# Moving one channel tile of a 31-tap convolution from TensorE to ScalarE and GpSimd, and reordering the weight stream around it

## What was changed

Tile 2 of the convolution is now computed by ScalarE (the product of every tap) and GpSimd (the sums), through a ring of three buffers, from the fourth turn of the `pw1` loop on. VectorE has tiles 0, 1, 3 and 4, and TensorE tiles 5 to 7, one bank for each, with 12 blocks per tap instead of 16; the order of the features in `pw1` and the taps is changed to suit. The sums for `shift` are made before the convolution on TensorE, and it is spread after tap 3 instead of tap 13. The stream carries the first four tiles of `pw2` ahead of the modulations C and N, so their halves are made in the `pw1` loop (two of the low halves on GpSimd), and two bites of N lie within the convolution.

```diff
-CONV_DVE = (0, 1, 2, 3)
+CONV_DVE = (0, 1, 3, 4)
+CONV_SIDE = 2
+CONV_PE = 5
+NPE = 8 - CONV_PE
+DVE_TAPS = {0: 31, 1: 31, 3: 31, 4: 31}
...
-    mod("C")
-    run([("conv_w_pw2", (0,), m * 128) for m in range(8)], FIRST, then=["N"])
+    run([("conv_w_pw2", (0,), m * 128) for m in range(8)], FIRST, then=["C", "N"])
...
+        scratch(1.02, tp=[5, 6, 7], part=[4])
+        scratch(1.06, ct=[5, 6, 7])
...
+            if s in (tile_turn["pw1", 15] + 3, tile_turn["pw1", 15] + 4):
+                return True
...
+            bank("norm", ("stat", "cs"), ("root", "cs"))
+            w.wait_ge(*on("cv", 0))
+            quarters("cs", Y[:, 0:512], 512, True, False, ("zsum", "cs"))
+            w.wait_ge(*on("cv", 1))
+            quarters("cs", Y[:, 512:1024], 512, False, True, ("sums", "cs"))
             w.wait_ge(*on("pad"))
-            for ct in range(4):
-                w.wait_ge(*on("u", 4 + ct))
             for i_ in range(CONVW + 1):
...
-                for ct in range(4):
+                for ct in range(NPE):
+                    if i_ == 0:
+                        w.wait_ge(*on("u", CONV_PE + ct))
                     for r in range(4):
                         rows = slice(32 * r, 32 * r + 32)
-                        src = U[rows, 4 + ct, :, i_:i_ + T] if i_ < CONVW else two(slots.at("shift")[rows, :])
-                        i = e.matmul(two(got[r][32 * ct:32 * ct + 32, :]), dg[rows, ct, q, :], src, start=i_ == 0, stop=i_ == CONVW)
...
+                        to = 32 * ((r + ct) % 4)
+                        src = U[rows, CONV_PE + ct, :, i_:i_ + T] if i_ < CONVW else two(slots.at("shift")[rows, :])
+                        i = e.matmul(two(got[ct][to:to + 32, :]), dg[rows, ct, q, :], src, start=i_ == 0, stop=i_ == CONVW)
...
+                if i_ == 24:
+                    feed("N")
                 if i_ % 3 == 2 and i_ < 30:
                     bite(1)
...
-                if i_ == 8:
-                    bank("norm", ("stat", "cs"), ("root", "cs"))
...
-                if i_ == 13:
+                if i_ == 3:
                     w.wait_ge(*on("root", "cs"))
                     widen("cs", 512, ("shift",), ring="norm")
...
-            bite(2)
...
+            def side_taps(n):
+                for k, i in side[:n]:
+                    wt = vec("conv_w_dw", i * 8 + k)
+                    w.wait_ge(*on("u", k))
+                    u = U[:, k, :, i:i + T]
+                    if k == CONV_SIDE and i == 0:
+                        e.activation(two(Y[:, k * 512:(k + 1) * 512]), u, ACT.Identity, bias=vec("conv_b_dw", k), scale=wt).then_inc(
+                            sig("act_tap", ("side", k, i)), 1)
...
+                    else:
+                        t = buf(1.02, "tp", ("tp", k, i), ("added", k, i))
+                        e.activation(two(t), u, ACT.Copy, scale=wt).then_inc(sig("act_tap", ("side", k, i)), 1)
+                del side[:n]
+
             for j in range(8):
                 hi_to(("pw1", 2 * j))
+                if j > 2:
+                    side_taps(3)
...
-            hi_to(("pw1", 15), 1)
             row(1, "C")
-            hi_to(("pw1", 15), 4)
...
-            lo_to(("pw1", 15), 2)
             mod_add("C")
...
-            lo_to(("pw1", 15), 4)
...
+            def side_adds(n):
+                for k, i in side[:n]:
+                    first = 0 if k == CONV_SIDE else DVE_TAPS[k]
+                    if i > first:
...
+                        e.tensor_tensor(y, y, slots.at(("tp", k, i)), ALU.add).then_inc(sig("pool_tap", *points), 1)
+                del side[:n]
+
+            for c in range(3):
+                diagonals(c)
+            for j in range(8):
+                lo_to(("pw1", 2 * j))
+                if j > 2:
+                    side_adds(3)
+                lo_to(("pw1", 2 * j + 1))
+                if j > 2:
+                    side_adds(3)
```

More of the change, by code:

```diff
@@ L292, in overlay @@
             return got
-        U, DG = overlay(("U", [128, 8, 2, 286], F32), ("DG", [128, 3, 4, CHUNK, 32], F32))
+        U, DG = overlay(("U", [128, 8, 2, 286], F32), ("DG", [128, 3, NPE, CHUNK, 32], F32))
         HID = [overlay((f"hid_h{l}", [128, 4096], F32R), (f"hid_l{l}", [128, 4096], F32R)) for l in range(2)]
@@ L326, in build @@
         slots.place(-1, "norm", "bank", [2, 3], [b[:, :] for b in banks[2:4]])
-        slots.place(-1, "conv", "bank", range(4, 8), [b[:, :] for b in banks[4:8]])
+        slots.place(-1, "conv", "bank", range(5, 8), [b[:, :] for b in banks[5:8]])
         slots.place(0, "dg", "dg", range(3), [DG[:, i, :, :, :] for i in range(3)])
@@ L744, in tensor @@
             part[0] = -1
-            got = [bank("conv", ("conv", r), ("fin", 4 + r)) for r in range(4)]
+            got = [bank("conv", ("conv", ct), ("fin", CONV_PE + ct)) for ct in range(NPE)]
             def norm_sums(k, first, last):
@@ L760, in tensor @@
                 dg = DG[:, c % 3, :, :, :]
-                for ct in range(4):
+                for ct in range(NPE):
+                    if i_ == 0:
+                        w.wait_ge(*on("u", CONV_PE + ct))
                     for r in range(4):
                         rows = slice(32 * r, 32 * r + 32)
-                        src = U[rows, 4 + ct, :, i_:i_ + T] if i_ < CONVW else two(slots.at("shift")[rows, :])
-                        i = e.matmul(two(got[r][32 * ct:32 * ct + 32, :]), dg[rows, ct, q, :], src, start=i_ == 0, stop=i_ == CONVW)
[L766 to L769, removed]
+                        to = 32 * ((r + ct) % 4)
+                        src = U[rows, CONV_PE + ct, :, i_:i_ + T] if i_ < CONVW else two(slots.at("shift")[rows, :])
+                        i = e.matmul(two(got[ct][to:to + 32, :]), dg[rows, ct, q, :], src, start=i_ == 0, stop=i_ == CONVW)
+                    if i_ == CONVW:
+                        i.then_inc(sig("pe_conv", ("conv", ct), *([("dgused", c)] if ct == NPE - 1 else [])), 1)
+                    elif q == CHUNK - 1 and ct == NPE - 1:
+                        i.then_inc(sig("pe_conv", ("dgused", c)), 1)
+                if i_ == 24:
+                    feed("N")
                 if i_ % 3 == 2 and i_ < 30:
@@ L787, in tensor @@
                     norm_sums(1, False, False)
-            feed("N")
-            norm_sums(2, False, False)
-            norm_sums(3, False, False)
+            for k in range(2, CONV_PE):
+                norm_sums(k, False, False)
             bite(1)
-            for k in range(4, 8):
+            for k in range(CONV_PE, 8):
                 norm_sums(k, False, k == 7)
@@ L1341, in scalar @@
             w.wait_ge(*rest_in)
+            side = [(CONV_SIDE, i) for i in range(CONVW)] + [(k, i) for k in CONV_DVE for i in range(DVE_TAPS[k], CONVW)]
+            def side_taps(n):
[6 more added lines that the diff above has]
+                            sig("act_tap", ("side", k, i)), 1)
+                    elif i == DVE_TAPS.get(k):
+                        t = buf(1.02, "part", ("part", k), ("cv", k))
+                        e.activation(two(t), u, ACT.Copy, scale=wt).then_inc(sig("act_tap", ("side", k, i)), 1)
+                    else:
+                        t = buf(1.02, "tp", ("tp", k, i), ("added", k, i))
+                        e.activation(two(t), u, ACT.Copy, scale=wt).then_inc(sig("act_tap", ("side", k, i)), 1)
+                del side[:n]
             for j in range(8):
                 hi_to(("pw1", 2 * j))
+                if j > 2:
+                    side_taps(3)
                 t = buf(1, "s", ("sg", j), ("ev", "pw1", 2 * j + 1))
@@ L1353, in conv_square @@
                 w.wait_ge(*on("fin", k))
-                e.activation(t, Y[:, k * 512:(k + 1) * 512], ACT.Square).then_inc(sig("act_sq", ("sq", "cv", k)), 1)
+                i = e.activation(t, Y[:, k * 512:(k + 1) * 512], ACT.Square)
+                i.then_inc(sig("act_sq", ("sq", "cv", k)), 1)
             preload(ACT.Sqrt)
@@ L1360, in scalar @@
                 sig("act_root", ("root", "cs"), ("rec", "cs")), 1)
-            t = buf(1, "s", "shift", ("conv", 3), ("fin", 3))
+            t = buf(1, "s", "shift", ("conv", NPE - 1), ("fin", 4), ("fin", CONV_SIDE))
             w.wait_ge(*on("spread", "cs"))
             e.activation(t, slots.at(("spread", "cs")), ACT.Copy).then_inc(sig("act_ev", ("shift",)), 1)
+            side_taps(len(side))
             conv_square(0)
             conv_square(1)
-            hi_to(("pw1", 15), 1)
             row(1, "C")
-            hi_to(("pw1", 15), 4)
             for k in range(2, 8):
@@ L2132, in vector @@
             w.wait_ge(*on("pad"))
-            taps = [(k, i) for pair in (CONV_DVE[c:c + 2] for c in range(0, len(CONV_DVE), 2)) for i in range(CONVW) for k in pair]
+            taps = [(k, i) for pair in (CONV_DVE[c:c + 2] for c in range(0, len(CONV_DVE), 2)) for i in range(CONVW) for k in pair
+                    if i < DVE_TAPS[k]]
             def tap(n=1):
@@ L2172, in vector @@
             tap(len(taps))
-            shift(2)
```

(54 more changed lines are left out.)

## The program it belongs to

```python
hx = rmsnorm(x, norm_g[i, 0]) * (1.0 + sc_x) + sh_x      # and the same for ctx
# conv_module(h):
#   h @ conv_w_pw1 + b_pw1 -> a, g ; u = a * sigmoid(g)
#   depthwise convolution over time, 31 taps, + conv_b_dw
#   layer norm over the features (conv_ln_g, conv_ln_b), silu
#   @ conv_w_pw2 + b_pw2
x = x + g_x * rmsnorm(yx, norm_g[i, 1])
```

## The kernel as it stood

| | |
|---|---|
| median of 3 runs | 1971.02 us (1968.39 to 1978.04) |
| span of the profiled execution | 1969.0 us |
| PE busy | 1889.2 us (96%) |
| DVE busy | 1201.8 us (61%) |
| ACT busy | 953.6 us (48%) |
| POOL busy | 542.5 us (28%) |
| chain that ended last | PE 82%, DVE 10%, ACT 5%, DMA 2% |

### One profiled run, no edit

The page is one execution under the profiler, slowest core; times in us unless marked ns, Lnnn a source line. Parts: engine busy times, 40 slices in busy tenths (PEclk is TensorE's granted clock), DMA queues, the critical chain, the costliest instruction groups (busy, mean ns, idle before and its releaser), DMA issues.

```text
span 1969.0 us, 36121 instructions
## 1 busy us (share of the span) xinstructions
PE 1889.2 (96%) x14718; PEld 1668.6 (85%) x14718; DVE 1201.8 (61%) x2440; ACT 953.6 (48%) x1709; POOL 542.5 (28%) x685
## 2 busy tenths in 40 slices
PE   6999999999998989999998999999999999999998
PEld 4855778888886857899987989999999899989997
DVE  4989763233338575655579675685648876567473
ACT  4314532232224477544456474565555556456464
POOL 1320010000001533000021222747373322374736
PEclk9999999999999999899999999999999999999999
DMA  9335442222224254655544444455554544545551
GB/s 358 128 108 206 151 150 96 97 97 97 97 97 171 86 193 175 211 182 182 183 160 175 142 136 160 165 168 172 194 182 152 174 148 133 168 150 178 187 178 59
DMA packets 84548, 307.24 MB, mean 156 GB/s; under 512 B 9376, under 2 KB 10656, under 8 KB 84128
## 3 DMA queue, kind: packets, MB, share of 16 engines
q1 hardware_dynamic: 84384, 304.94, 45.4%
HBM read 303.86 MB, written 1.05 MB: 155 GB/s over the span
## 4 chain that ended last, share of the span: by engine, by line
PE 82%; DVE 10%; ACT 5%; DMA 2%; issue 1%; SPq 0%; POOL 0%; DVEq 0%; ACTq 0%
PE pb L540 18%; PE pb L542 18%; PE pb L541 18%; PE pb L513 7%; PE pb L514 6%; PE pb L519 6%; DVE wlo L1897 2%; DMA raw<-wstream 2%; ACT whi L1237 1%; PE pb L591 1%; DVE Y L2146 1%; PE pb L765 1%; PE pb L924 1%; PE pb L1108 1%; PE pb L1121 1%
## 5 line engine op out<-in xcount | busy, mean ns | idle before, releaser
L540 PE MATMUL pb<-Hh,whi 128*128 128x256 f32 (+1 forms) x2304 | 701.8, 305 | 1.8 <-DVE SM L2480 1.6
L542 PE MATMUL pb<-Hh,wlo 128*128 128x256 f32 (+1 forms) x2304 | 694.6, 301 | 0.0
L541 PE MATMUL pb<-Hl,whi 128*128 128x256 f32 (+1 forms) x2304 | 694.6, 301 | 0.0
L1237 ACT ACTIVATE whi<-raw 128x1024 fp32r<-128x1024 f32 x468 | 489.3, 1054 | 318.1 <-PE pb L542 171.2
L2855 POOL TENSOR_TENSOR wlo<-raw,whi 128x256 fp32r<-128x256 f32 x576 | 434.9, 790 | 734.9 <-ACT whi L1237 733.9
L1897 DVE TENSOR_TENSOR wlo<-raw,whi 128x1024 fp32r<-128x1024 f32 x324 | 421.2, 1305 | 344.1 <-ACT whi L1237 343.7
L540 PEld LDWEIGHTS pb<-Hh,whi 128*128 128x128 f32 x2304 | 441.9, 192 | 22.9 <-DVE SM L2480 2.5
L541 PEld LDWEIGHTS pb<-Hl,whi 128*128 128x128 f32 x2304 | 442.2, 192 | 15.0
L542 PEld LDWEIGHTS pb<-Hh,wlo 128*128 128x128 f32 x2304 | 442.0, 192 | 15.0
L513 PE MATMUL pb<-Hh,whi 128*128 128x256 f32 (+1 forms) x528 | 161.2, 327 | 4.6 <-ACT Hh L1311 3.2
L514 PE MATMUL pb<-Hh,wlo 128*128 128x256 f32 (+1 forms) x528 | 158.8, 322 | 0.0
(11 more groups left out here) (333 smaller groups left out, 2952.6 us busy)
## 6 DMA issues: line engine op xcount, KB each, us to landing
raw<-wstream SPq DMA_DIRECT2D x572, 512.0 KB, 3.5
X<-xin SPq DMA_DIRECT2D x2, 1024.0 KB, 7.7
out<-X SPq DMA_DIRECT2D x8, 128.0 KB, 1.8
CON<-consts SPq DMA_DIRECT2D x1, 926.0 KB, 8.6
VEC<-vecs SPq DMA_DIRECT2D x1, 662.0 KB, 9.5
CON<-consts SPq DMA_DIRECT2D x1, 147.0 KB, 3.8
VEC<-vecs SPq DMA_DIRECT2D x1, 88.0 KB, 2.0
```

What stands on the lines that cost most here:

```text
L540: e.matmul(dst, hi, xh, start=k == 0, stop=False)
L541: e.matmul(dst, hi, xl, start=False, stop=False)
L542: i = e.matmul(dst, lo, xh, start=False, stop=k == kt - 1)
L1237: e.activation(whi[:, s % NPIECE, :], raw[:, p % NRAW, :], ACT.Copy).then_inc(sig("act_hi", ("hi", p)), 1)
```

## Timing with the edit

The kernel now needs 1.3% more time.

The changed kernel takes 1997.82 us (median of 5 runs, 1996.62 to 2003.07), the kernel before in the same comparison 1973.7 us: ratio 1.0132, 95% interval 1.0113 to 1.0151. It is slower by 1.3%. The span of the profiled execution is 1995.1 us against 1969.0 us.

The account below looks back on a forecast made before the run. VectorE's last 58 taps and TensorE's 31 convolution steps bound 121 to 184 us side by side; 6 us from an earlier last eviction plus 3 from the late bite make 9, perhaps 1 more: 1961.5 us, range 1956 to 1968.

Parts of the forecast that it names:

- keep its four tiles: VectorE in the convolution: still four tiles, so its saving is only the wait for the shift, about 5 us.
- may stretch beside it, by up to 0.07 us each: VectorE's taps beside GpSimd's sums: 0.735 us each in the first 62 against 0.666 in the later 58.
- the sum of 9 us: Path to `pw2`: 6 us from the earlier last eviction plus 3 from the late bite, perhaps 1 more.
- The strongest way to the other side: ScalarE, held by GpSimd through three buffers, delivers late; TensorE starves in `pw1` for 20 us: 1982 us; slower 0.08.
- The late bite: Modulation bite that `pw2` waits on until 184.1 us: about 3 us of wait and product leave the path.
- VectorE's wait of 4.97 us for the shift: VectorE stands still until the shift arrives; this wait is its saving, about 5 us.
- The last eviction: End of TensorE's convolution tiles: last eviction near 166 us, 6 us earlier.
- TensorE's steps: Convolution steps losing 4 of 16 blocks: 0.95 us by estimate instead of 1.1, 5 us less.
- the two bites of N that came in: Bites of N coming into TensorE's convolution: 2 us more.
- The low halves of `pw2`: Two low halves moving ahead of VectorE's wait: they take up to 2 of the about 5 us saved.

Follow-up runs that it names:

- the early shift alone: Kernel before with only the shift sums ahead of the convolution, spread after tap 3, evictions bank by bank; no side tile: 1969.38 us, ratio 0.998 (0.9967 to 0.9993).

## Looking back

### Why the prediction was wrong

It said 1961.5 us (1956 to 1968), with 0.08 for slower; the kernel took 1997.82 us.

**The main cause: GpSimd's sums hold VectorE's taps back, one for one.** The forecast had VectorE keep its four tiles and, in the sum, its time for them. In the changed kernel 58 taps of the `pw1` loop took 71.5 us, before 57 took 42.2; six taps beside sums took 1.70 us each, free of them 0.67. The five turns of the loop that hold the sums, from VectorE's eviction of the `U` of tile 2 to that of the last `U`, took 85.5 us, before 54.4. With the sums cut to one column, and nothing else changed, they took 57.7 us and the kernel 1971.49 us, ratio 1.0005 to before. With ScalarE's products cut instead they took 85.5 us and the kernel 1994.79 us. With half of the sums wide they took 71.9 us and the kernel 1985.23 us.

**The step that failed was the cost of the sums to VectorE, which the sum left out and the text put too low.** The prediction knew that taps ran slower beside GpSimd, and wrote that they "may stretch beside it, by up to 0.07 us each", some 4 us for the 58 taps of the loop; the sum of 9 us had no term for it. The 0.07 was the excess of the loop spread over all taps: 0.735 against 0.666 us. But in the loop before GpSimd was busy for only 9.4 of 53 us, with 8 instructions of 256 columns from 68 us on. The right divisor was GpSimd's instructions: 57 taps took 42.2 us where the free rate of 0.666 gives 38.0, so 4.2 us for 8, 0.53 us for 256 columns, by estimate about 1.05 us for the 512 of a sum and 30 us for the 29 sums of the loop. Cutting them to one column gave 27.8 us back, 0.96 us each. All numbers for the estimate stood in the profile before.

**The wrong side effect was named as the danger.** The strongest way to the other side was ScalarE held by GpSimd through three buffers, TensorE starving for 20 us and 1982 us. TensorE did starve, but behind VectorE: it waited 8.6 us for VectorE's low halves and 17.3 us for its taps. ScalarE did wait for GpSimd (17.4 us), but no wait of TensorE or VectorE in the loop ends on ScalarE.

**The gain behind the loop was sized at 9 us; 5.4 came.** The parts of it:
- The late bite was put at 3 us. From the start of the first Hh, the normalized tile that `pw2` multiplies, to `pw2` there are 0.8 us, before 3.9, so this was right, and VectorE's wait of 4.97 us for the shift is gone as forecast. From the first eviction to Hh another 0.8 us were won.
- The last eviction was to come 6 us earlier. From the last `U` to the first eviction there are 47.4 us, before 48.9: 1.5 us. TensorE's steps were put at 0.95 us with 12 blocks instead of 16. Three steps took 3.14 us against 3.34, so 1.05 against 1.11 us each. Taking a quarter of the blocks saved 0.07 us a step, 2 us in all and not 5, and the two bites of N that came in cost about as much.

**The low halves of `pw2` were booked as up to 2 us of VectorE's time; they cost 3.4 us of the loop.** With the whole change but no side tile, the five turns took 57.8 us and the kernel 1974.61 us, ratio 1.0016 (1.0007 to 1.0026). With the stream order, those low halves and the two bites put back as before, the turns took 54.4 us, as in the kernel before, and the kernel 1969.38 us, ratio 0.998 (0.9967 to 0.9993). The two on VectorE take 1.2 us each; eight taps beside the eight instructions on GpSimd took 8.74 us instead of 5.38.

**What the exclusion is over.** With GpSimd's sums replaced by memsets of the same tile, twelve taps beside four low halves and six memsets took 9.94 us, before beside the low halves alone 9.95, and the kernel took 1970.73 us. VectorE's eviction of `U`, which has one input in PSUM, took 743 ns, before 745, though three of the six lay beside GpSimd's sums or low halves, while its low halves with two SBUF inputs rose from 1211 to 1826 ns. The Trainium skill, SBUF — State Buffer, Who interferes with whom, states that a VectorE instruction with two SBUF inputs contends with a GpSimd instruction that reads SBUF and not with one that only writes it. The taps agree, at 1.03 us for a sum of 512 columns. But two inputs are not the only case here: the first tap of a tile, a TENSOR_SCALAR that reads `U` alone, took 533 ns when free, up to 956 beside GpSimd's low halves in the run with one-column sums, and one of them 888 beside a memset. What a memset spares is shown for the two-input taps only.

Left open: the gain of the early shift alone has an interval that ends near 1, so its size (2.6 us by the medians) is loosely known. With one-column sums the rest of the change came out as nothing: 4.3 us were won behind the last `U` and 3.3 lost in the five turns, where the low halves of `pw2` lay. Where the remaining microsecond went is not shown.

### What to carry to other kernels

Work with SBUF inputs that is moved to GpSimd beside a VectorE that reads two SBUF tensors was not free capacity here: where VectorE is the bottleneck, add the time that each GpSimd instruction takes from it (here 1.0 us for 512 fp32 columns with two inputs) to VectorE's sum, and compare that with doing the work on VectorE, where a tap of the same tile costs 0.67 us. Taken so, the 30 sums on GpSimd cost VectorE half again as much as computing the tile itself would have (by estimate 31 us against 21 for 31 taps). Read the price from a trace by dividing the excess by the number of the other engine's instructions, not by one's own.

### What the runs showed that was not expected

- Who waits is not even. In the loop sums and taps alternate, but later in the changed kernel the last sum met a row of taps and, by the profile's rough spans of GpSimd, came through only after more than ten of them:

```profile
161.53 11.70 POOL L2933 TENSOR_TENSOR Y<-Y,tmpb 128x512 f32<-128x512 f32 x1 [21.07 <-ACT tmpb L1364]
```

```profile
154.90 15.98 DVE L2176 SCALAR_TENSOR_TENSOR Y<-U,VEC,Y 128x512 f32<-128x512 f32 x24
170.80 1.28 DVE L2197 TENSOR_TENSOR Y<-Y,tmpb 128x512 f32<-128x512 f32 x2
```

  The 24 taps ran at 0.67 us each, unslowed, while the sum ended only at 173.2 us. A sum beside taps took 1.7 us in the loop, so most of its 11.70 us were waiting. With sums of one column the same one took 9.44 us. Why VectorE keeps the way here and yields in the loop was not tried.
- A step of 12 blocks of 32 x 32 takes 1.05 us and one of 16 takes 1.11 us: a quarter fewer blocks save 6% of the time.
